# Queries and gates of the image tokens by seven block products in fp32

## The edit

For all pairs but the first of a layer, the image tokens' queries and gates are no longer 16 matmuls of 512 columns. The product of weights (two halves of outputs: queries and gates; two halves of inputs) with tokens (two halves of tokens, two of inputs) is made by Strassen's scheme in Winograd's form: seven block products of 4 matmuls with 256 columns each. VectorE makes four sums of the tokens once a layer, four sums of weights ahead of each pair, and seven sums of results for each pair. Results fill four banks in turn: products 1 and 6, 5 and 2, 3 and 7, and 4. ScalarE copies product 1, scales the queries in place (B and C), and makes the gate's tanh from the summed gates in SBUF. In layer 0 the sums of tokens and of weights lie in `XC`, which GpSimd loads again from the input before the end of the layer; in layer 1 they lie in unused columns. The diff, cut to its core:

```diff
+GROUPS = [(1, 6), (5, 2), (3, 7), (4,)]
...
     parts = 2 if layer == 0 else 1
+    if i:
+        return with_products(layer, i, kind, j, parts)
     def through(what, parts):
...
+def with_products(layer, i, kind, j, parts):
+    def through(what, parts):
+        return [("mm", i, what, part, k) for part in parts for k in range(KT)]
+    def products(*groups):
+        return [("st", i, group, p, k) for group in groups for p in GROUPS[group] for k in range(4)]
+    latent = range(1, parts)
+    queries = products(0, 1, 2) + through("q", latent)
+    gates = products(3) + through("g", latent)
+    last = [("sums", i + 1)] if i + 1 < len(PAIRS) else []
+    if kind == "B":
+        return through("k", range(2)) + queries + through("v", range(2)) + products(3) + [("v_tokens", i)] \
+            + through("g", latent) + [("gate", i)] + last
+    if j == 0:
+        out = through("k", range(2)) + queries
+        if kind == "A":
+            out.append(("norm_k", i))
+        out += [("vt", i, t, k) for t in range(6) for k in range(KT)]
+        if kind == "A":
+            out.append(("norm_q", i))
+        return out + [("rope_k", i)] + gates + [("gate", i), ("rope_q", i)] + last
+    if kind == "A":
+        queries.append(("norm_q", i))
+    return queries + gates + [("gate", i), ("rope_q", i)] + last
 def weight(item):
     what = item[0]
     if what == "mm":
         return 2 if item[3] == 0 else 1
+    if what in ("st", "gate", "sums"):
+        return what == "st"
     return {"vt": 0.5, "v_tokens": 2.5, "norm_k": 3, "norm_q": 3, "rope_k": 2, "rope_q": 2}[what]
...
         out_stored = sem("out_stored")
+        def token_sum(layer, x, k):
+            if layer == 0:
+                return XC[:, 2 * x + k // 2, k % 2 * 256:k % 2 * 256 + 256]
+            y = 4 * x + k
+            if y < 12:
+                return U[:, y, N:NA]
+            return (GATE_T, SG[:, 0, :], SG[:, 1, :], Q[:, 0, :])[y - 12][:, N:NA]
+        def weight_sum(x):
+            return XC[:, 2 * x:2 * x + 2, N:NA].rearrange("p a (b n) -> p a b n", n=P)
+        def quarter(w, k_half, tile):
+            return w[:, 4 * k_half:4 * k_half + 4, tile * P:tile * P + P].rearrange("p (a b) n -> p a b n", b=2)
+        def half_of(tokens, kind, half):
+            if kind != "B":
+                return tokens[:, half * 256:half * 256 + 256]
+            return tokens[:, 0:N].rearrange("p (c r) -> p c r", r=ROWS)[:, :, 4 * half:4 * half + 4]
+        def like_half(kind, source):
+            return source if kind != "B" else source.rearrange("p (r c) -> p c r", c=GRID_W)
         def key_tiles(kind, t):
...
                 elif what == 1:
                     load_mod_rows(x)
+                elif what == 3:
+                    pool.wait_ge(gates_made, len(PAIRS) - 1)
+                    pool.dma_start(XC[:, :, :], A["x0"]).then_inc(x_back, 16)
                 else:
                     load_mod_vectors(1)
-            pool.wait_ge(h_scaled, 4 * KT)
+            pool.wait_ge(gates_made, 2 * (len(PAIRS) - 1))
             pool.dma_start(XC[:, :, N:NA], A["ctx2"]).then_inc(ctx2_loaded, 16)
...
+                    elif what == "st":
+                        _, i, group, p, k = item
+                        if (group, p, k) == (0, 1, 0):
+                            weights["q"] = next_unit().rearrange("p (k n) -> p k n", k=KT)
+                            buf_of[i] = kv % 2
+                            if i == 1:
+                                pe.wait_ge(token_sums, layer + 1)
+                        if k == 0 and p == GROUPS[group][0]:
+                            use = next_pj()
+                        if (p, k) in ((6, 0), (3, 0)):
+                            pe.wait_ge(weight_sums, me.next("weight_sums"))
+                        w = weights["q"]
+                        if p in (1, 2, 4):
+                            lhsT = w[:, k if p == 1 else 4 + k, P * (p == 4):P * (p == 4) + P]
+                        else:
+                            x = {5: 0, 6: 1, 7: 2, 3: 3}[p]
+                            lhsT = XC[:, 2 * x + k // 2, N + k % 2 * P:N + k % 2 * P + P]
+                        if p in (1, 2):
+                            rhs = HT[:, k if p == 1 else 4 + k, 0:256]
+                        elif p == 3:
+                            rhs = HT[:, 4 + k, 256:512]
+                        else:
+                            rhs = token_sum(layer, {5: 0, 6: 1, 7: 2, 4: 3}[p], k)
+                        a = 256 * GROUPS[group].index(p)
+                        last = mm(PJ[use[0]][:, a:a + 256], lhsT, rhs, k == 0, k == 3)
+                        if k == 3 and p == GROUPS[group][-1]:
+                            last.then_inc(pj_filled, 1)
+                            if group == 2:
+                                raw_use["q", i] = use
+                                if PAIRS[i][0] == "B":
+                                    q_ready[i] = ("scaled", None)
+                            if group == 3 and nq == N:
                                 unit_done()
                     elif what == "vt":
...
                             else:
                                 square((use, dst, n))
+                    elif what == "st":
+                        _, i, group, p, k = item
+                        if k == 0 and p == GROUPS[group][0]:
+                            use = me.next_pj()
+                        if k < 3 or p != GROUPS[group][-1]:
+                            continue
+                        kind, j = PAIRS[i]
+                        if group == 0:
+                            act.wait_ge(pj_filled, use[2])
+                            act.activation(PART1, PJ[use[0]][:, 0:256], ACT.Copy).then_inc(part1_copied, 1)
+                        elif group == 2:
+                            products_use = use
+                            if kind != "A":
+                                act.wait_ge(pj_free[use[0]], use[1] + 1)
+                                act.activation(Q[:, i % 2, 0:N], Q[:, i % 2, 0:N], ACT.Copy, scale=HD ** -0.5)\
+                                    .then_inc(queries_made, 1)
+                            elif nq == N and j == 0:
+                                waiting = (use, Q[:, i % 2, :], N)
+                            elif nq == N:
+                                square((use, Q[:, i % 2, :], N))
+                        elif group == 3:
+                            act.wait_ge(pj_free[use[0]], use[1] + 1)
+                            act.activation(GATE_T[:, 0:N], SG[:, i % 2, 0:N], ACT.Tanh, scale=0.5)\
+                                .then_inc(gate_tanh, 1)
                     elif what == "vt":
                         if item[2] in (0, 4) and item[3] == 0:
...
                                 .then_inc(pj_free[use[0]], 1)
+                    elif what == "st":
+                        _, i, group, p, k = item
+                        if k == 0 and p == GROUPS[group][0]:
+                            use = me.next_pj()
+                        if k < 3 or p != GROUPS[group][-1]:
+                            continue
+                        kind = PAIRS[i][0]
+                        out = PJ[use[0]]
+                        first, second = out[:, 0:256], out[:, 256:512]
+                        queries = [half_of(Q[:, i % 2, :], kind, half) for half in range(2)]
+                        gates = [SG[:, i % 2, half * 256:half * 256 + 256] for half in range(2)]
+                        if group == 0:
+                            dve.wait_ge(part1_copied, me.next("part1_copied"))
+                            dve.tensor_tensor(PART2, PART1, second, ALU.add).then_inc(pj_free[use[0]], 1)
+                            dve.wait_ge(pj_free[use[0]], use[1] + 1)
+                        elif group == 1:
+                            dve.wait_ge(pj_filled, use[2])
+                            dve.tensor_tensor(queries[0], like_half(kind, PART1), like_half(kind, second), ALU.add)
+                            dve.tensor_tensor(PART5, PART2, first, ALU.add).then_inc(pj_free[use[0]], 1)
+                            dve.wait_ge(pj_free[use[0]], use[1] + 1)
+                        elif group == 2:
+                            dve.wait_ge(pj_filled, use[2])
+                            dve.tensor_tensor(queries[1], like_half(kind, PART5), like_half(kind, first), ALU.add)
+                            dve.tensor_tensor(PART1, PART2, second, ALU.add)
+                            dve.tensor_tensor(gates[1], PART5, second, ALU.add).then_inc(pj_free[use[0]], 1)
+                            dve.wait_ge(pj_free[use[0]], use[1] + 1)
+                        else:
+                            dve.wait_ge(pj_filled, use[2])
+                            dve.tensor_tensor(gates[0], PART1, first, ALU.add).then_inc(pj_free[use[0]], 1)
+                            dve.wait_ge(pj_free[use[0]], use[1] + 1)
+                    elif what == "gate":
+                        dve.wait_ge(gate_tanh, me.next("gate_tanh") - (nq > N))
```

(81 more changed lines are left out.)

## What the kernel has to compute

```python
def layer(x, cx, c_silu, cctx_silu, norm_w, ada_w, ada_b, w_in, w_out, qn, kn, rpb, sink, cos, sin, need_ctx):
    ...
    hx = rmsnorm(x, norm_w) * (1 + scale[:, None, :]) + shift[:, None, :]
    hc = rmsnorm(cx, norm_w) * (1 + scale_c) + shift_c
    px = split_cols(hx @ w_in)
    pc = split_cols(hc @ w_in)
    ya, yca = global_gqa(px[0], px[1], px[2], pc[0], pc[1], pc[2], cos, sin, qn, kn, need_ctx)
    yb, ycb = neighbourhood_attn(px[3], px[4], px[5], pc[3], pc[4], pc[5], rpb, need_ctx)
    yc_, ycc = window_gqa(px[6], px[7], px[8], pc[6], pc[7], pc[8], cos, sin, sink, need_ctx)
    ux = jnp.concatenate([ya, yb, yc_], axis=-1) * jax.nn.silu(px[9])
    x = x + gate[:, None, :] * (ux @ w_out)
    ...
```

## Where the time went without the edit

| | us |
|---|---|
| median of 3 runs (3146.1 to 3153.19) | 3146.27 |
| the profiled execution's own time | 3150.18 |
| its span | 3148.1 |
| TensorE busy (PE) | 2958.5 (94%) |
| VectorE busy (DVE) | 1236.6 (39%) |
| ScalarE busy (ACT) | 781.8 (25%) |
| share of the chain that ended last: PE | 84% |
| of it, projections into BIG (PE BIG L755) | 46% |
| of it, projections into PJ (PE PJ L755) | 21% |
| of it, DVE and ACT | 9% and 5% |

### Its profile

The page is one execution under the profiler, slowest core; times in us unless marked ns, Lnnn a source line. Parts: engine busy times, 40 slices in busy tenths (PEclk is TensorE's granted clock), DMA queues, the critical chain, the costliest instruction groups (busy, mean ns, idle before and its releaser), DMA issues.

```text
span 3148.1 us, 33763 instructions
## 1 busy us (share of the span) xinstructions
PE 2958.5 (94%) x13428; PEld 1535.1 (49%) x13428; DVE 1236.6 (39%) x2397; ACT 781.8 (25%) x1370; POOL 92.9 (3%) x164
## 2 busy tenths in 40 slices
PE   7999988999999989999998799999999998999998
PEld 3556555655555555554443354444443434444442
DVE  1455564675024556681356653111112543111112
ACT  3223444332022245341343102010012122010011
POOL 0000000000000000010000100000000000000000
PEclk9999999999999999999999999999999999999999
DMA  6222221223112323233111014999997224999996
GB/s 263 72 92 72 79 87 61 68 79 122 67 53 100 125 90 125 87 122 136 54 67 40 15 67 187 410 421 421 422 420 305 73 76 172 405 421 421 421 421 283
DMA packets 90525, 584.47 MB, mean 186 GB/s; under 512 B 10176, under 2 KB 10176, under 8 KB 29216
## 3 DMA queue, kind: packets, MB, share of 16 engines
q1 hardware_dynamic: 69696, 502.56, 39.9%
q0 software_dynamic: 20704, 80.16, 7.9%
HBM read 580.58 MB, written 2.10 MB: 185 GB/s over the span
## 4 chain that ended last, share of the span: by engine, by line
PE 84%; DVE 9%; ACT 5%; issue 1%; DMA 1%; DVEq 0%; SPq 0%; ACTq 0%; POOL 0%
PE BIG L755 46%; PE PJ L755 21%; PE BIG L1412 4%; PE PJ L1010 3%; PE PT L989 3%; PE BIG L972 2%; PE BIG L976 1%; DVE SPILL L1845 1%; ACT ARENA L1572 1%; ACT ARENA L1562 1%; DVE STAT L1981 1%; PE PT L755 1%; PE PT L1388 0%; DMA W<-in_units 0%; ACT ARENA L1517 0%
## 5 line engine op out<-in xcount | busy, mean ns | idle before, releaser
L755 PE MATMUL PJ<-HT,W 128*128 128x512 f32 (+1 forms) x1792 | 648.0, 515 | 22.6 <-ACT ARENA L1544 11.0
L755 PE MATMUL BIG<-ARENA 128*64 128x512 f32 (+1 forms) x2368 | 474.3, 465 | 4.8 <-DVE ARENA L2266 2.5
L755 PEld LDWEIGHTS PJ<-HT,W 128*128 128x128 f32 x1792 | 337.3, 193 | 279.2 <-issue 240.5
L755 PEld LDWEIGHTS BIG<-ARENA 128*64 128x64 f32 (+1 forms) x2368 | 236.2, 165 | 230.7 <-issue 223.9
L755 PE MATMUL BIG<-HT,W 128*128 128x512 f32 (+1 forms) x768 | 321.0, 579 | 5.5 <-DVE CONST L2027 3.6
L755 PE MATMUL BIG<-W,ARENA 128*64 128x512 f32 (+1 forms) x1280 | 285.6, 576 | 18.4 <-DVE ARENA L2149 18.3
L755 PE MATMUL BIG<-ARENA,W 128*128 128x512 f32 (+1 forms) x768 | 289.7, 539 | 1.5 <-ACT ARENA L1729 1.5
L1572 ACT ACTIVATE ARENA<-PT 128x512 f32<-128x512 f32 (+1 forms) x280 | 150.0, 571 | 467.8 <-PE PT L989 466.5
L2295 DVE SCALAR_TENSOR_TENSOR XC<-BIG,MOD,XC 128x512 f32<-128x512 f32 x128 | 90.2, 747 | 379.6 <-PE BIG L1412 379.6
L755 PEld LDWEIGHTS BIG<-HT,W 128*128 128x128 f32 x768 | 146.8, 192 | 177.3 <-issue 166.5
L1845 DVE CUSTOM_DVE_ANT_0 SPILL<-W,VEC 128x1024 bf16<-128x1024 f32 x168 | 215.2, 1281 | 7.6 <-DMA W<-in_mod_rows 1.6
(11 more groups left out here) (254 smaller groups left out, 2188.9 us busy)
## 6 DMA issues: line engine op xcount, KB each, us to landing
ARENA<-in_exp_w SPq DMA_DIRECT2D x168, 1024.0 KB, 18.2
W<-in_exp_w SPq DMA_DIRECT2D x144, 1024.0 KB, 16.8
W<-in_units SPq DMA_DIRECT2D x89, 1024.0 KB, 4.9
HT<-in_exp_w SPq DMA_DIRECT2D x72, 1024.0 KB, 22.0
W<-in_mod_rows POOLq DMA_DIRECT2D x128, 512.0 KB, 3.9
ARENA<-in_bias_b POOLq DMA_DIRECT2D x16, 448.0 KB, 5.6
XC<-in_x SPq DMA_DIRECT2D x1, 3072.0 KB, 10.3
W<-in_mod_vectors POOLq DMA_DIRECT2D x2, 1024.0 KB, 6.2
```

Of the source, the lines that this page charges most:

```text
L755: ins = pe.matmul(out, lhsT, rhs, start=start, stop=stop)
```

## Measured

Slower: a run takes 2.3% more time than it did.

The changed kernel took 3223.64 us (median of 4 runs, 3214.28 to 3226.36) against 3149.73 us for the kernel before in the same runs: a ratio of 1.0227, interval [1.0205, 1.0248], slower by 74 us. The profiled execution was the fastest of the four, at 3214.28 us; its span is 64.4 us longer than that of the kernel before.

The account below looks back on a forecast made before the run. It took TensorE to bound the part that changes. From 3146 us it took 35 us of saved matmuls and added 14 us of waits for VectorE (8 and 6 us), giving 3125 us, range 3106 to 3152 us.

Parts of the forecast that it names:

- from VectorE's average to TensorE's waits: In attention, VectorE is busy about half the time, so most of its 126 us more fits into idle time.
- The saving of seven products for eight: Image queries and gates on TensorE: 1.73 us less in each of 11 pairs of 2 layers, 38 us in all.
- the twelve additional matmuls of a pair: On TensorE, some 10 ns each, 3 us in all, leaving 35 us of the 38 us saved.
- VectorE's added work: Four sums of weights at 0.692 us and seven of results at 0.424 us: 5.7 us a pair, 126 us in all.
- Banks that VectorE frees late: Banks of PJ freed later because sums of weights stand ahead of the output's scaling on VectorE: 6 us.
- The chain from the results to the rotation: Gate needs a sum before its tanh, query rotation stands behind it on VectorE: 0.5 us on 16 later pairs, 8 us.
- The way to the slower side: VectorE, strictly in order, holds TensorE for over a third of its 126 us, 45 us: 3156 us; chance of slower 0.13.

## Afterwards

### Why the prediction was wrong

It forecast 3125 us, 0.7% faster, and the kernel became 2.3% slower: 3223.6 against 3149.7 us. The step that failed leads from VectorE's average to TensorE's waits: because VectorE was busy for half of the time, most of the 126 us added to it was taken to fit in between, and only 14 us to reach TensorE. TensorE's waits in attention rose by 70.1 us, from 90.7 to 160.8 us.

- **The saving of seven products for eight: right.** It put 0.433 us on a matmul of 256 columns and 35 to 38 us on the whole. The trace has eight in 3.46 us, 0.4325 us each, so 28 in place of 16 of 512 columns take 1.73 us off each of 22 pairs. The 3 us that it put on the twelve additional matmuls of a pair appear in no run: a matmul of 256 columns takes half of one of 512 (0.4325 and 0.865 us).
- **VectorE's added work: right in size.** It put 0.692 us on a sum of weights and 0.424 us on a sum of results, 126 us in all. The trace has 684 to 692 and 414 to 466 ns, and VectorE's busy time rose by 126.9 us, sums of tokens included.
- **Banks that VectorE frees late, put at 6 us: the step that failed most.** It named the mechanism, sums of weights ahead of the output's scaling, and mis-sized it. TensorE's waits for that scaling rose from 5.6 to 46.9 us. This is the main cause, over half of the 74 us lost: with the sums moved behind the scaling, all of the work kept, the kernel took 3184.7 us, 39 us less, and these waits fell to 11.7 us. The reason is where the sums stand: gate, four sums and two modulation vectors, 5.9 us in a row, at the very point where TensorE has only scores and transposes to do before it needs the bank. An average of 50% busy says nothing of that point. The Trainium skill, page "PSUM — Partial Sum Buffer", section "Engine vs sequencer instructions", calls VectorE's queue strict FIFO; the output that was ready at 996.5 us and scaled at 1001.3 us agrees.
- **The chain from the results to the rotation, put at 0.5 us on 16 pairs, 8 us: two waits were left out.** TensorE's waits for the rotation rose from 10.9 to 19.2 us, by 8.3 us. That the size fits is luck: with the sums of results cut to 8 columns these waits were 21.3 us, so the length of one more sum did not make them. Put at nothing was the norm of the queries, which had lost what covered it: eight matmuls of 512 columns and a tile's output, scores and transposes stood between its sum of squares and the rotation, and four matmuls of 256 columns do now. In layer 1 three pairs wait 4.59 us each for the norm, mostly for ScalarE's part of it, where nothing waited before, and from one such pair to the next 43.4 us pass instead of 36.1 us. Giving four more matmuls to that place cut each wait to 2.87 us, but put more sums ahead of the gate, and the kernel was 9 us slower than with the sums of weights moved alone. Put at nothing, too, was the time that outputs wait for a bank that sums of results free: with these sums cut to 8 columns such waits fell from 19.6 to 4.2 us and the kernel took 3203.0 us, 21 us less than with all of them.
- **The lower clock: left out.** Time lost to it in attention, by the granted clock in stretches of 10 us, rose from 10.2 to 40.8 us, and TensorE's busy time there fell by 6.1 us where 38 us of matmuls are gone. How much of it adds to the kernel's time is open: with unused matmuls in the three waits for the norm the clock came back behind them and the time did not fall, but they also held TensorE longer, 6.7 us in all.
- **The way to the slower side** was named, VectorE in strict order, at 3156 us with a third of its added work on the path. With the 38 us saved, the loss was 74 + 38 = 112 us, over twice the 45 us that it allowed; 39 us of it are shown to come from the place of the sums of weights.

What stays open: with the sums of weights and of results all cut to 8 columns the kernel took 3159.5 us, 0.28% above the kernel before, though the products still save 38 us. The waits left there (21.3 us for the rotation, 13.8 us for the norm, 12.9 us for the output's scaling) say where: layer 0's attention is by then 5.6 us faster than before, and all that is left of the loss lies in layer 1, with the norm's waits. How the waits share the time with the clock was not taken apart, and no order with a tile's work between norm and rotation was run.

### What to carry to other kernels

Fewer multiplications pay only if the sums that replace them find a place in another engine's order where nothing behind them is awaited: here the same four sums cost 39 us more in front of an output's scaling than behind it. Price added work at the point where it stands, by what the bottleneck engine still has to do before it needs the next result, and not by the engine's average. And look at what was covering a chain, matmuls and the slot that it stood in, before taking it away.

### What the runs showed of the hardware

A sum on 8 columns took 155 to 169 ns where one on 512 took 684 to 692 ns and one on 256 about 415 ns, so making operations narrower leaves a fixed part: eleven sums of a pair still take 11 x 0.16, about 1.8 us. The same sum of 256 columns from PSUM took 587 to 615 ns when it took another order of tokens (pairs of B), against 411 to 423 ns.
